# The input projection's 80 odd columns first, as stationary tiles, and the norms under the last block

### What is the reference?

```python
h = x @ ev_w_in[j]                      # (256, 2048) @ (2048, 4176)
c_q, c_kv, k_r, g_q, g_k, g_v, g_lr, g_o = jnp.split(h, EVEN_SPLITS, axis=-1)
#  512,  512,  64, 512, 512, 1024,  16, 1024 columns
...
# mla: q from rms_norm(c_q), kv from rms_norm(c_kv), the shared key from apply_rope(k_r)
q = jnp.einsum('bsr,rhd->bshd', rms_norm(c_q, g_q), w_uq)
kv = jnp.einsum('bsr,rhd->bshd', rms_norm(c_kv, g_kv), w_ukv)
k_rot = apply_rope(k_rope, cos, sin)
...
# gla: the decay gate from the 16 low-rank columns
log_g = jax.nn.log_sigmoid((gate_lr @ w_gk2 + b_gk2).astype(jnp.float32)) / GLA_GATE_NORM
...
mix = jnp.concatenate([o_a, o_b], axis=-1) @ ev_w_out[j]
x = layer_norm(ALPHA * x + mix, ...)
x = layer_norm(ALPHA * x + grouped_moe(x, ...), ...)
```

### What does the change do?

The 64 columns of the rotary key and the 16 of the gate's low-rank input leave their places among the others and form one group of 80, which is computed first. There the weights are stationary (128 x 80) and the tokens move (256 of them), so that the result lies transposed in one bank, 80 x 256, and is copied to `tailT`. The 64 rows of the key are transposed back after the first full block; the 16 rows of the gate need no transpose. The other 4096 columns are eight full blocks, which follow. The squares, the reciprocal, the root and the scaling of the compressed inputs, and the rotation of the key, are moved ahead of the last block's copy on ScalarE and VectorE. The PSUM fills after the projection start at bank 2 instead of bank 0, and the first of them no longer wait for the copies of the last block.

```diff
...
-W_IN = 4176
-CQ, CKV, KR, GQ, GK, GV, LR, GO = 0, 512, 1024, 1088, 1600, 2112, 3136, 3152
+W_IN = 4096
+CQ, CKV, GQ, GK, GV, GO = 0, 512, 1024, 1536, 2048, 3072
+TAIL = ROPE + GRANK
...
+def bank_of(k):
+    return (k + 2) % 8
...
-                load(0, j, unit(w_in0, 0, j))
+                load(0, j, A["ev_w_in_tail"][j], n=TAIL)
             for j in range(4):
-                load(1, j, unit(w_in0, 1, j))
+                load(1, j, unit(w_in0, 0, j))
             with sp.Fori(1, IN0_FULL // 2) as i:
                 for h in range(2):
                     for j in range(4):
                         sp.wait_ge(used, 8 * i + (4 * h + j - 7))
-                        load(h, j, unit(w_in0, 2 * i + h, j))
+                        load(h, j, unit(w_in0, 2 * i + (h - 1), j))
             sp.dma_start(X[:], x_v).then_inc(x_in, 16)
             for j in range(4):
                 sp.wait_ge(used, 4 * (IN0_FULL - 2) + j + 1)
-                load(0, j, A["ev_w_in_tail"][j], n=W_IN - IN0_FULL * NB)
+                load(0, j, unit(w_in0, IN0_FULL - 1, j))
...
-                gemm_unit(0, 0, j)
+                wait_low(pe, 0, j)
+                for c in range(4):
+                    t = 4 * j + c
+                    ins = three(bank[0][0:TAIL, 0:SEQ], hi(j, TAIL)[:, c, :], lo(j, 0, TAIL)[:, c, :], xT_hi[:, t, :],
+                                xT_lo[:, t, :], t == 0, t == KT - 1)
+                ins.then_inc(used, 1)
             gemm_block(1, 1)
+            pe.wait_ge(gemm_out_a, 1)
+            for a in range(TT):
+                ins = pe.transpose(bank[7][:, a * ROPE:(a + 1) * ROPE], tailT[0:ROPE, a * P:(a + 1) * P],
+                                   const[0:ROPE, 0:ROPE])
+            ins.then_inc(kr_filled, 1)
...
-            gemm_block(IN0_FULL, 0, W_IN - IN0_FULL * NB)
-            pe.wait_ge(gemm_out_a, IN0_FULL + 1)
-            pe.wait_ge(gemm_out_v, IN0_FULL + 1)
+            gemm_block(IN0_FULL, 0)
+            pe.wait_ge(gemm_out_a, IN0_FULL)
+            pe.wait_ge(gemm_out_v, IN0_FULL)
...
-            b = begin("lrT")
-            for a in range(TT):
-                ins = pe.transpose(b[0:GRANK, a * P:(a + 1) * P], H[:, a, LR:LR + GRANK], ident)
-            end(ins)
             for w, (name, c0) in enumerate((("cqT", CQ), ("ckvT", CKV))):
                 for a in range(TT):
                     b = begin(name, a)
+                    if (w, a) == (1, 1):
+                        pe.wait_ge(kr_rotated, 1)
                     pe.wait_ge(c_normed, 2 * w + a + 1)
                     for t in range(4):
                         ins = pe.transpose(b[:, t * P:(t + 1) * P], H[:, a, c0 + t * P:c0 + (t + 1) * P], ident)
                     end(ins)
             b = begin("krT")
-            pe.wait_ge(kr_rotated, 1)
+            pe.wait_ge(gemm_out_a, IN0_FULL + 1)
+            pe.wait_ge(gemm_out_v, IN0_FULL + 1)
             for a in range(TT):
                 ins = pe.transpose(b[0:ROPE, a * P:(a + 1) * P], kr_rot[:, a, :], ident)
...
-                split(0, js=[j])
-            def in0_out(b, half, n=NB):
+                split(0, n=TAIL, js=[j])
+            def in0_out(b, half):
 
                 act.wait_ge(used, 4 * b + 4)
-                act.copy(H[:, 0, bass.ds(b * NB, n)], bank[2 * half][:, 0:n]).then_inc(gemm_out_a, 1)
+                act.copy(H[:, 0, bass.ds((b - 1) * NB, NB)], bank[2 * half][:]).then_inc(gemm_out_a, 1)
+            split(1)
+            act.wait_ge(used, 4)
+            act.copy(tailT[:], bank[0][0:TAIL, 0:SEQ]).then_inc(gemm_out_a, 1)
             with act.Fori(0, IN0_FULL // 2 - 1) as i:
                 for p in range(2):
-                    split(2 * i + p + 1, h=(p + 1) % 2, count=i + (p + 1) // 2)
-                    in0_out(2 * i + p, p)
-            split(IN0_FULL - 1)
-            in0_out(IN0_FULL - 2, 0)
+                    split(2 * i + (p + 2), h=p, count=i + 1)
+                    in0_out(2 * i + (p + 1), (p + 1) % 2)
+            act.wait_ge(gemm_out_v, 3)
+            for w in range(2):
+                for a in range(TT):
+                    ge(act, rms_sq, 2 * w + a - 1)
+                    act.activation(squares[:, a, :], H[:, a, w * RANK:(w + 1) * RANK], ACT.Square,
+                                   accum_out=att[:, 2 * w + a:2 * w + a + 1]).then_inc(rms_sq, 1)
             act.wait_ge(trig_ready, 1)
             act.activation(sinT[:], ropet[:, 0], ACT.Sin).then_inc(trig_done, 1)
             act.activation(cosT[:], ropet[:, 1], ACT.Sin).then_inc(trig_done, 1)
-            split(IN0_FULL, n=W_IN - IN0_FULL * NB)
+            split(IN0_FULL)
             in0_out(IN0_FULL - 1, 1)
-            in0_out(IN0_FULL, 0, W_IN - IN0_FULL * NB)
-            act.wait_ge(gemm_out_a, IN0_FULL + 1)
-            act.wait_ge(gemm_out_v, IN0_FULL + 1)
+            act.wait_ge(rms_rec, 1)
+            act.activation(att[:, 8:12], att[:, 4:8], ACT.Sqrt).then_inc(rms_root, 1)
+            in0_out(IN0_FULL, 0)
...
-            for w in range(2):
-                for a in range(TT):
-                    ge(act, rms_sq, 2 * w + a - 1)
-                    act.activation(la[:, a, :], H[:, a, w * RANK:(w + 1) * RANK], ACT.Square,
-                                   accum_out=att[:, 2 * w + a:2 * w + a + 1]).then_inc(rms_sq, 1)
-            act.wait_ge(rms_rec, 1)
-            act.activation(att[:, 8:12], att[:, 4:8], ACT.Sqrt).then_inc(rms_root, 1)
             for a in range(TT):
                 b = filled("gqT", a)
                 out_(act.mul(gqT[:, :, a * P:(a + 1) * P], b[:].rearrange("p (h s) -> p h s", h=GH), GDK ** -0.5))
-            b = filled("lrT")
             act.wait_ge(ones_set, 1)
-            out_(act.copy(lrT[0:GRANK, :], b[0:GRANK, 0:SEQ]))
+            act.copy(lrT[0:GRANK, :], tailT[ROPE:TAIL, :]).then_inc(lr_ready, 1)
...
-            split(IN0_FULL - 1)
-            in0_out(IN0_FULL - 2, 0)
-            split(IN0_FULL, n=W_IN - IN0_FULL * NB)
+            split(IN0_FULL)
             in0_out(IN0_FULL - 1, 1)
-            in0_out(IN0_FULL, 0, W_IN - IN0_FULL * NB)
-            dve.memset(lrT[:], 1.0).then_inc(ones_set, 1)
-            dve.wait_ge(gemm_out_a, IN0_FULL + 1)
-            dve.wait_ge(gemm_out_v, IN0_FULL + 1)
...
+            dve.wait_ge(rms_sq, 4)
+            chain(dve.tensor_scalar(att[:, 4:8], att[:, 0:4], 1.0 / RANK, EPS, ALU.mult, ALU.add))
+            chain.wait()
+            dve.reciprocal(att[:, 4:8], att[:, 4:8]).then_inc(rms_rec, 1)
+            dve.wait_ge(rms_root, 1)
+            dve.wait_ge(gemm_out_a, 3)
+            for w in range(2):
+                for a in range(TT):
+                    v = H[:, a, w * RANK:(w + 1) * RANK]
+                    dve.tensor_scalar(v, v, att[:, 8 + 2 * w + a:9 + 2 * w + a], None, ALU.mult) \
+                        .then_inc(c_normed, 1)
             dve.wait_ge(trig_done, 2)
-            k1, k2 = H[:, :, KR:KR + HALF], H[:, :, KR + HALF:KR + ROPE]
+            dve.wait_ge(kr_filled, 1)
+            k_raw = bank[7][:, 0:TT * ROPE].rearrange("p (a d) -> p a d", a=TT)
+            k1, k2 = k_raw[:, :, 0:HALF], k_raw[:, :, HALF:ROPE]
...
```

More of the change, by code:

```diff
@@ L182 @@
 FILLS = (
-    [("gqT", t, "a") for t in range(TT)] + [("lrT", 0, "a")]
+    [("gqT", t, "a") for t in range(TT)]
     + [("cqT", t, "v") for t in range(TT)] + [("ckvT", t, "v") for t in range(TT)]
@@ L267, in build @@
         att = sb("att", [P, 96], offset=st_at)
+        tailT = sb("tailT", [TAIL, SEQ], offset=st_at + 384)
+        squares = sb("squares", [P, 2, RANK], offset=st_at + 384 + 4 * SEQ)
         o = [split_at]
@@ L340, in build @@
         bsT = over("bsT", [P, GROUPS], o4)
-        end = max(st_at + 400, o3[0], o4[0])
+        end = max(st_at + 384 + 4 * SEQ + 8 * RANK, o3[0], o4[0])
         assert base + end <= nc.sbuf_usable_end, (base + end, nc.sbuf_usable_end)
@@ L366, in build @@
         trig_ready, trig_done = sem("trig_ready"), sem("trig_done")
+        kr_filled, lr_ready = sem("kr_filled"), sem("lr_ready")
         rms_sq, rms_rec, rms_root, c_normed, kr_rotated, ones_set = (sem(n) for n in (
@@ L734, in begin @@
                     emptied(*FILLS[k - 8][:2])
-                return bank[k % 8]
+                return bank[bank_of(k)]
             def emptied(name, i=0):
@@ L767, in _ @@
             pe.wait_ge(bias_in, 16)
-            emptied("lrT")
+            pe.wait_ge(lr_ready, 1)
             for a in range(TT):
@@ L1294, in _ @@
             act.activation(cosT[:], ropet[:, 1], ACT.Sin).then_inc(trig_done, 1)
-            split(IN0_FULL, n=W_IN - IN0_FULL * NB)
+            split(IN0_FULL)
             in0_out(IN0_FULL - 1, 1)
-            in0_out(IN0_FULL, 0, W_IN - IN0_FULL * NB)
-            act.wait_ge(gemm_out_a, IN0_FULL + 1)
-            act.wait_ge(gemm_out_v, IN0_FULL + 1)
+            act.wait_ge(rms_rec, 1)
+            act.activation(att[:, 8:12], att[:, 4:8], ACT.Sqrt).then_inc(rms_root, 1)
+            in0_out(IN0_FULL, 0)
             def filled(name, i=0):
```

(59 more changed lines are left out.)

### What did one profiled run look like?

One profiled execution on the slowest core, in us unless ns is written; L12 is line 12 of the kernel. 1 busy time (PEld: TensorE's weight loads), 2 busy tenths in 40 slices (PEclk: granted clock), 3 DMA queues, 4 the chain that ended last, 5 costly groups with the idle time before them and its releaser, 6 DMA issues.

```text
span 1767.5 us, 19687 instructions
## 1 busy us (share of the span) xinstructions
PE 1602.8 (91%) x7961; PEld 950.3 (54%) x7961; DVE 666.6 (38%) x910; ACT 432.1 (24%) x539; POOL 29.4 (2%) x26
## 2 busy tenths in 40 slices
PE   6999999996999989989859999996999989999993
PEld 5888785884334343343328878785434336334331
DVE  5445134645113132323164464555232322123226
ACT  4334235424111110011034453334101010101102
POOL 1000000000000000000022000000000000000000
PEclk9999799997999999999969999998999998999996
DMA  9554232654999999999976555454799997989993
GB/s 373 215 190 157 76 116 72 240 192 161 403 421 421 421 421 421 422 422 420 421 304 238 190 222 184 143 191 190 302 421 421 421 421 286 363 352 397 422 421 150
DMA packets 74967, 531.19 MB, mean 301 GB/s; under 512 B 8433, under 2 KB 8977, under 8 KB 11010
## 3 DMA queue, kind: packets, MB, share of 16 engines
q1 hardware_dynamic: 72882, 518.06, 73.2%
q0 software_dynamic: 2000, 11.95, 1.8%
HBM read 527.88 MB, written 2.10 MB: 300 GB/s over the span
## 4 chain that ended last, share of the span: by engine, by line
PE 80%; DMA 9%; DVE 6%; ACT 3%; issue 1%; POOL 0%; SPq 0%; DVEq 0%; ACTq 0%
PE bank L990 33%; PE bank L664 10%; PE bank L665 10%; PE bank L666 10%; DMA w_all<-in_moe_w_down 8%; PE bank L956 4%; PE bank L1025 3%; PE bank L788 2%; PE bank L1011 2%; DVE X L2037 1%; ACT y_hi L1439 1%; PE bank L1063 1%; PE bank L861 1%; DVE small L1619 1%; DVE X L1643 1%
## 5 line engine op out<-in xcount | busy, mean ns | idle before, releaser
L990 PE MATMUL bank<-w_all,xg 128*64 128x512 f32 x2048 | 457.5, 598 | 6.3 <-DMA w_all<-in_moe_w_up 4.9
L664 PE MATMUL bank<-w_hi,T_hi 128*128 128x512 f32 (+1 forms) x800 | 313.0, 391 | 20.5 <-DVE w_lo L1596 18.0
L665 PE MATMUL bank<-w_lo,T_hi 128*128 128x512 f32 (+1 forms) x800 | 311.2, 389 | 0.0
L666 PE MATMUL bank<-w_hi,T_lo 128*128 128x512 f32 (+1 forms) x800 | 311.1, 389 | 0.0
L1596 DVE TENSOR_TENSOR w_lo<-w_land,w_hi 128x2048 fp32r<-128x2048 f32 (+1 forms) x96 | 214.3, 2240 | 223.7 <-ACT w_hi L1244 223.7
L990 PEld LDWEIGHTS bank<-w_all,xg 128*64 128x64 f32 x2048 | 142.4, 137 | 284.6 <-issue 281.9
L1244 ACT CAST w_hi<-w_land 128x2048 fp32r<-128x2048 f32 (+1 forms) x100 | 184.4, 1854 | 267.9 <-PE bank L666 260.6
L990 PE MATMUL bank<-w_all,hT 128*64 128x512 f32 x992 | 228.3, 603 | 6.0 <-DMA w_all<-in_moe_w_down 6.0
L2037 DVE SCALAR_TENSOR_TENSOR X<-bank,weight,X 128x512 f32<-128x512 f32 x256 | 174.5, 744 | 76.1 <-PE bank L1025 76.0
L2026 DVE TENSOR_TENSOR y_lo<-bank,y_hi 128x512 fp32r<-128x512 f32 x62 | 42.6, 688 | 401.1 <-ACT y_hi L1439 401.1
L664 PEld LDWEIGHTS bank<-w_hi,T_hi 128*128 128x128 f32 x800 | 153.4, 192 | 51.8 <-issue 19.0
(11 more groups left out here) (273 smaller groups left out, 1017.5 us busy)
## 6 DMA issues: line engine op xcount, KB each, us to landing
w_all<-in_moe_w_gate SPq DMA_DIRECT2D x128, 1024.0 KB, 13.4
w_all<-in_moe_w_up SPq DMA_DIRECT2D x128, 1024.0 KB, 15.5
w_all<-in_moe_w_down SPq DMA_DIRECT2D x128, 1024.0 KB, 18.8
w_land<-in_ev_w_in SPq DMA_DIRECT2D x32, 1024.0 KB, 4.9
w_land<-in_od_w_in SPq DMA_DIRECT2D x32, 1024.0 KB, 4.8
w_land<-in_ev_w_out SPq DMA_DIRECT2D x16, 1024.0 KB, 4.8
w_land<-in_od_w_out SPq DMA_DIRECT2D x16, 1024.0 KB, 4.8
w_land<-in_att_w SPq DMA_DIRECT2D x7, 1024.0 KB, 4.8
```

Source lines behind the costliest of these rows:

```text
L664: pe.matmul(dst, hi_l, hi_r, start=start, stop=False)
L665: pe.matmul(dst, hi_l, lo_r, start=False, stop=False)
L666: return pe.matmul(dst, lo_l, hi_r, start=False, stop=stop)
L990: ins = pe.matmul(dst[halves[h], :], cols(c), U.weights(q, pos + h)[:, c, :], start=start and c == 0, stop=stop and c == 3)
```

### How fast was the old version?

| what | value |
| --- | --- |
| median of 3 runs | 1772.05 us (1770.36 to 1775.62) |
| the profiled execution | 1769.29 us |
| its span | 1767.5 us |
| mean granted TensorE clock | 0.957 |
| PE busy | 1602.8 us (91%) |
| DVE busy | 666.6 us (38%) |
| ACT busy | 432.1 us (24%) |

### What was predicted before the run?

TensorE was taken to set the end where the change acts. 22.4 us removed, less 5.9 and 0.3 us, gave 16.2 us net, of which 15.5 us was kept: 1756.5 us, range 1751.5 to 1762.

### What happened to the run time?

Change in run time: -1.0%.

The changed kernel takes 1754.65 us (median of 4, 1752.56 to 1757.56), against 1772.72 us for the kernel before (median of 4): 18.1 us less, ratio 0.9898 with a 95% interval of 0.9877 to 0.9920. The forecast was 1756.5 us. The profiled execution's span fell from 1767.5 to 1750.8 us, by 16.7 us.

What follows compares the result with a forecast made beforehand.

Steps and rivals of the forecast that it cites:

- the whole stretch of 15.7 us: End of the input projection: the 80-column block takes 15.7 us for 96 matmuls, at the 1.2 GHz clock for nearly all of it.
- What would be removed, 22.4 us: Between last full block and query projection: 27.4 us shrink to 5 us, for 26 transposes and the gate projection.
- The price at the start, 5.9 us for later weights and 0.3 us for two transposes: Start: 2.2 MB more ahead of the first full block's weights, at 2.7 us per MB; two rotary-key transposes add 0.3 us.
- paced by token and small weight tiles: Start: the 80 columns' 48 matmuls of 256 moving columns are paced by arriving token tiles and small weight tiles.
- All that follows moves along, 15.5 us kept of 16.2: After the query projection: all later work, expert weights too, follows TensorE's progress and moves along; 15.5 us of gain kept.
- The strongest way to the other side: Start: slow token loads, first full block 16 us later, expert weights' end unchanged, 6 us low clock: 1778 us; slower, 0.02.

### Why was the prediction right, and where its terms were off?

**The main cause.** The time went out of the stretch between the last full block of the input projection and the query projection: 27.4 us before, 4.9 us after; 6.4 us of that were given back at the start, where the last full block now ends that much later. The largest part is the form of the 80 odd columns. As 96 matmuls with the tokens stationary they took 15.7 us; as 48 matmuls with the weights stationary and 256 tokens moving they take 5.6 us in the very same place. Four kernels with the norms under the last block show it in the measured time, each as a ratio to the kernel before: old form last 0.9965 (1770.53 us), old form first 0.9959 (1766.91 us), new form last 0.9889 (1756.82 us), new form first, which is the change, 0.9898 (1754.65 us). So the form is worth 13.5 us at the end and 10.8 us at the start, and the place of the 80 columns 1 to 2 us in either form, which isn't clear of noise. The second part is the norms: put back behind the last block, they cost 5.9 us in the chain, and the kernel took 6.9 us more (1763.79 us, ratio 0.9937 against 0.9898); by the traces 1.0 us of that comes from a low clock at the start. That the first transposes no longer wait for the copies of the last block was not tested by itself; before, TensorE stood idle for 0.43 us there:

```profile
208.06 1.30 PE L747 MATMUL bank<-const,H 128*128 128x128 f32 x5 [0.43 <-DVE H L1663]
```

**Why the old form was slow.** Each of its matmuls had its own weight load of 128 columns, so 80 moving columns came every 0.112 us, no sooner than 256 moving columns come in the new form (0.116 us). The windows show the weight loads busy all the time in that stretch (9.00 of 9.00 us). Later in the same trace 16 matmuls with loads of 128 columns and only 2 moving columns took 1.84 us, some 0.11 us each:

```profile
241.53 1.84 PE L803 MATMUL bank<-const,lg 128*128 128x2 f32 x16
```

So the pace didn't come from the moving columns. That it is the number of load columns, and not a fixed time for each pair of load and matmul, no run here separates. "TensorE: Matmul & The Clock Gate" of the Trainium skill, section "LDWEIGHTS (loading the stationary operand)", has the load's time as the columns of the stationary operand divided by 1.2, in ns, from which 107 ns for 128 columns is an estimate. The trace's 0.112 us is close to it. The other half of the 10.1 us is the clock: some 5 us into that stream the granted clock fell, and the matmuls came every 0.213 us. Why it fell in this stream and not in the new form's is not shown. The prediction took the whole stretch of 15.7 us as one figure from the trace and did not ask how much of it was the clock: at the high clock the 96 matmuls would have taken 96 x 0.112 = 10.8 us, and the low clock added 4.9 us.

**What would be removed, 22.4 us.** The prediction took the 27.4 us between the last full block and the query projection and left 5 us of it, for 26 transposes and the gate projection at the high clock. This step was right: 4.9 us were left, and 27.4 - 4.9 = 22.5 us removed.

**The price at the start, 5.9 us for later weights and 0.3 us for two transposes.** The prediction had 2.2 MB more ahead of the first full block's weights, at 2.7 us a megabyte. The sum, 6.2 us, came out: the last full block ends 6.4 us later. But that was luck, as two errors of some 1.5 us cancel. The first full block's weights landed at 19.11 us for 11.61 us, 7.5 us later and not 5.9 us, and its first matmul ran 7.4 us later. Bytes alone, at that rate, were too little; in the changed kernel's profiled execution even the first token tile was taken up 2.2 us later (8.56 for 6.33 us), while with the norms put back and with the old form first the weights landed at 18.5 us, 6.9 us later. What delays them beyond the bytes stays open. The prediction also had the 80 columns paced by token and small weight tiles; they ran from 12.78 to 21.1 us without a gap, at first one matmul every 0.213 us, and TensorE then stood idle for 2.22 us before the first full block. Against the later weights stands a term that the prediction left out: in the kernel before, TensorE's first matmuls of 512 columns came every 0.43 us up to about 19 us and every 0.23 us from then on, which cost some 1.6 us. In the changed kernel's execution the 80 columns take that slow beginning, and the full blocks start at full pace. This isn't sure to be so each time: with the same start and the norms put back, TensorE was idle for 2.64 us and the first full block ran at half pace up to about 26.6 us.

**All that follows moves along, 15.5 us kept of 16.2.** The prediction took the net gain up to the query projection, 16.2 us, and kept 15.5 us of it at the end. The query projection starts 16.1 us sooner. Behind it the state updates of the gated attention (32 matmuls) took 6.55 us before and 4.91 us after, as the clock did not fall there, and the output projection starts 17.7 us sooner (294.45 for 312.18 us). That 1.6 us can't be put down to the change: the kernel before with only the norms moved has 4.91 us there too, and the one with the 80 columns last in the new form 6.55 us. From there to the end 1.0 us was given back between these two executions. No run follows that 1.0 us, and it is less than the 5 us by which executions of the changed kernel differ. The medians differ by 18.1 us, 2.6 us more than forecast, and the 95% interval of the ratio, 14 to 22 us, holds both.

**The strongest way to the other side** that the prediction named was a first full block 16 us later, with the gain lost and the low clock on top. It did not come: the block starts 7.4 us later. Even with the 80 columns first in the old form it came only 15.2 us later than before (31.16 for 15.98 us), and that kernel was still faster than the one before (ratio 0.9959), because the stretch behind the last full block was short there as well (4.9 us).

### What carries over to other kernels?

For a matmul with an odd, narrow side, compare both ways round by the spacing of the matmuls times their number: here 96 x 0.112 us against 48 x 0.116 us, and the second also kept the high clock. At the high clock the traces have 0.112 us for 80 moving columns behind a load of 128, 0.116 us for 256 behind a load of 80, and 0.227 us for 512 behind a load of 128. So behind a load of 128 columns a narrower moving side saved nothing below 0.11 us. Only then ask where to put it; the start of a kernel is no free place, as what is put there delays the first large load. Here the last full block ended 6.4 us later for it, about as much as the 5.6 us that the short form takes at the end. Work of other engines that the next stage waits for belongs under the last long block ahead of it: by the traces it was worth 5.9 us when nothing else filled the wait, and 3.75 us when something did.

### What did the runs show of the hardware that was not expected?

**A full row of "PE busy" doesn't hold the clock.** In the old form at the end, TensorE shows busy for 9.00 of 9.00 us, with no gap, and the granted clock is 0.54; in the new form it is busy for 5.60 of 5.60 us at 1.00. In the old form at the start, the pace stayed at half for 25 us in which TensorE never stood idle.

**The slow beginning isn't in the granted clock.** In all six kernels TensorE's first matmuls came at half the later pace: 0.213 us for 256 columns (and for 80 behind a load of 128), 0.43 us for 512. The granted clock reads 1.00 over that time, as in these windows of the kernel with the 80 columns first in the old form:

```profile
14.00:20.00 6.00, 6.00 (x30) 6.00 (x30) 3.26 (x4) 4.21 (x5) 1.12 (x2) 1.00 1.02 424
20.00:26.00 6.00, 6.00 (x30) 6.00 (x30) 4.58 (x2) 2.32 (x2) 0.00 (x0) 1.00 1.01 421
```

By the timeline these matmuls came every 0.213 us (the count of 30 takes in those that reach over an edge of the window), where the same matmuls at the end of the kernel before came every 0.112 us at first. By the Trainium skill, "TensorE: Matmul & The Clock Gate", section "What's actually happening", the array's clock is halved by default and activity releases it. The half pace at the start agrees. The release is less simple than that here: with the old form first, TensorE worked for 25 us at half pace before it came. The column of the granted clock shows none of this: at the start of a kernel the spacing of the matmuls is to be read, not the granted clock.

**The same work falls in and out of the high clock.** The 32 matmuls of the state updates took 6.55 us in the kernel before, 4.91 us in the changed one, and 8.12 us with the norms put back, in windows with granted clocks of 0.81, 1.00 and 0.62. The windows of these three kernels over that stage, in this order, each in a fence of its own:

```profile
243.00:252.00 9.00, 8.41 (x43) 7.24 (x43) 6.04 (x15) 0.18 (x1) 0.00 (x0) 0.81 0.12 50
```

```profile
227.00:233.00 6.00, 5.41 (x36) 4.65 (x36) 4.46 (x11) 0.18 (x1) 0.00 (x0) 1.00 0.15 59
```

```profile
234.00:243.00 9.00, 8.41 (x36) 7.13 (x36) 5.38 (x13) 0.18 (x1) 0.00 (x0) 0.62 0.12 46
```

No code differs there, so some 3 us in one such stage come and go with the clock. Where two traces differ by a microsecond or two, that is to be looked at before a cause is sought in the change.
